# Moving the relative-bias table of a two-layer decoder step from the shared K/V stage to the output gate stage

## The chip, the cores and the metric

The kernel runs on one core of a Trainium2 chip. The metric is the device time of one execution in microseconds (us). The core has five engines that run their own instruction lists side by side: TensorE (PE in the profile) multiplies matrices, VectorE (DVE), ScalarE (ACT) and GpSimd (POOL) work on tiles, SyncE (SP) here only issues DMA transfers. They wait for each other through semaphores.

## What is computed

One inference step of a decoder with two layers, for 512 prompt tokens and 8 x 4 sample tokens of width 1024, in f32. The part that matters here is the bias of the second layer's attention: a table `rel_bias` of 32 buckets by 16 heads is looked up by the distance between query and key, and added to the scores.

```python
h = h + gl[:, :D] * sigmoid(gl[:, D:])          # layer 0: state space layer, then the output gate (GLU)
h = h + conv_ffn(h)                             # up, causal convolution, down
h = h + (p @ w_ple_in) * sigmoid(rms(h) @ w_ple_gate)
k, v = rms(s @ w_k), s @ w_v                    # shared K/V from the residual stream
q = rms(xn @ w_q)                               # layer 1: window attention
bias = rel_bias[t5_bucket(max(d, 0))]           # d = query position - key position
s = where(0 <= d <= 128, q @ k.T / 8 + bias, -inf)
```

Then layer 1 has its own convolution FFN and its own per-layer embedding.

## The kernel before, in words

Weights are used in strips of 128 output columns. For each strip SyncE issues a load into one of two halves of the buffer RAW, GpSimd splits it into a high and a low part in one of two halves of SPL (lines 532 to 535), and TensorE makes three products per 128 rows of the input, twice for two halves of the tokens (`product`, line 694). A strip with 1024 input rows is 48 products. The chain of semaphores is fixed: SyncE issues the load of a strip when GpSimd has done the split of the strip two before it (`split_done`, line 380 in `stream`); GpSimd splits when the load is in and TensorE has done the strip two before (`strip_done`); TensorE starts a strip when its split is done. The order of strips is one list for the whole kernel: output gate 16 ("glu"), up projection 44, down projection 16 (two loads per output), per-layer embedding 8 ("ple"), K and V 4, Q 8, and then layer 1's.

The output gate stage takes strips in pairs: one of the gate half, to which ScalarE applies the sigmoid (`gate`), and one of the value half, which VectorE multiplies in and adds to the residual H. Strips are counted from 0 here, in the order of use.

The bias table is made after layer 0. ScalarE loads the 33 x 16 table RB and the one-hot matrix OHB (lines 1355, 1356) at the end of the down projection, VectorE sets RB's last row to a large negative number (line 1866), and TensorE multiplies the two into `MI[0:16, 0, 0:384]` (line 855) ahead of the K projection: for every head, one row over all distances. ScalarE copies it to RBR and writes it to DRAM (`bias_rows`, line 1365), 128 times for each of the 16 heads, 3 MB, so that a read with a row length one shorter gives each query its own shift of the row. SyncE, between its loads for the query projection, waits for that write (`rows_out`, inside the first turn of the loop over 8 strips of w_q), reads 2 MB of it back as BIAS (line 438), and reads four small pieces of SBT per strip (line 440). VectorE uses BIAS when the attention scores come (line 1926).

A DMA engine is not an engine of the list above: all transfers, from SyncE's queue (q1 in the views) and from ScalarE's queue (q10), run on the same 16 DMA engines.

RBR, RB and OHB lie in memory that is free only in the attention part; the tiles at the start of that region hold the state space layer's data up to the output gate.

Of the kernel before, what the change touches and what calls it, by code (L numbers as in the profile page):

```python
# [18 lines left out]
F32 = mybir.dt.float32  # L19
# [6 lines left out]
P = 128  # L26
# [9 lines left out]
NBLK = SEQ // STEPS  # L36
# [3 lines left out]
PAIRS = 32  # L40
# [12 lines left out]
NBUCK = 32  # L53
MAXD = 128
PLE = 256
SLOT = 11
EPS = 1e-6
NEG = -1.0e30
BW = 384
# [3 lines left out]
C_ID, C_OH, C_BM, C_SEL, C_W = 0, 128, 128 + BW, 164 + BW, 292 + BW  # L63
# [39 lines left out]
class Chain:  # L103
# [5 lines left out]
    def link(self, ins):  # L109
        self.k += 1  # L110
        ins.then_inc(self.sem, 1)
        at = self.base + self.k
        self.eng.wait_ge(self.sem, at if self.i is None else self.i * self.per + at)
# [11 lines left out]
def build(nc, x_prompt, x_sample, state_ssm_re, state_ssm_im, state_ffn_conv, cache_k_win, cache_v_win,  # L125
# [5 lines left out]
    with ExitStack() as ctx:  # L131
# [23 lines left out]
        def sem(name):  # L155
            name, _ = shared(name)
            if name not in sems:
                sems[name] = ctx.enter_context(nc.semaphore(name))
            return sems[name]
# [20 lines left out]
        perm = Region(base)  # L180
# [74 lines left out]
        fst = Region(perm.at)  # L255
# [4 lines left out]
        HSMP = yst("HSMP", [P, KC, 32])  # L260
        FSO = nc.alloc_sbuf_tensor_at("FSO", [PAIRS, 2, P], F32, offset=xs_at)
        VSO = nc.alloc_sbuf_tensor_at("VSO", [P, 2, 2, P], F32, offset=xs_at + 1024)
        PST = nc.alloc_sbuf_tensor_at("PST", [P, 5, PLE], F32, offset=fst.at + 32)

        at = Region(perm.at)
# [5 lines left out]
        KTP = at("KTP", [P, KVH * HD])  # L272
        KCT = at("KCT", [P, 2, NSEQ, WIN])
        VCS = at("VCS", [P, NSEQ, KVH * HD])
        RBR = at("RBR", [16, BW])
        RB = at("RB", [NBUCK + 1, 16])
        OHB = at("OHB", [NBUCK + 1, BW])
        BM = at("BM", [P, 32 + RQ])
        SNK = at("SNK", [P, 16])
        SNKS = at("SNKS", [P, KVH])  # L280
# [39 lines left out]

        def strip_of(name, n):
            return n + first[name]

        block = ctx.enter_context(nc.Block())
        outs = [0]
# [4 lines left out]
        def _(sp):  # L330
# [84 lines left out]
            stream("up0", up_parts(0))  # L415
            stream("down0", down_parts(0))
            stream("ple0", ple_parts(0))
            flat = bias_rows.rearrange("h a n -> h (a n)")

            def window(h0, h1, rows, cols):  # L420

                v = flat[h0:h1, 127:127 + rows * (BW - 1)].rearrange("h (t s) -> h t s", s=BW - 1)
                return v[:, :, 0:cols]

            for s in range(4):
                sp.wait_ge(sem("split_done"), strip_of("kv", s) - 1)
                sp.dma_start(RAW[:, s % 2, 0:KC, :], columns((w_k, w_v)[s // 2], (s % 2) * P)).then_inc(LOAD[s % 2], 64)
# [1 line left out]
            for s in range(8):  # L429
                p2, r = s // 4, s % 4  # L430
                sp.wait_ge(sem("split_done"), strip_of("q", s) - 1)
                for a in range(2):
                    sp.dma_start(RAW[:, s % 2, 0:KC, HD * a:HD * a + HD],
                                 columns(w_q[0], (8 * p2 + 4 * a + r) * HD, HD)).then_inc(LOAD[s % 2], 32)
                if s == 0:

                    sp.wait_ge(sem("rows_out"), 16)
                    sp.dma_start(BIAS[:], window(0, 16, P, 256).rearrange("h t s -> t h s")).then_inc(sem("bias_in"), 16)
                for k in range(KVH):
                    sp.dma_start(SBT[16 * s:16 * s + 16, k, :], window(RQ * k, RQ * k + RQ, STEPS, WIN + STEPS)).then_inc(sem("sbt_in"), 16)  # L440

# [106 lines left out]
        def _(pe):  # L548
# [153 lines left out]
            def glu(i, ready=None, free=True, between=(None, None)):  # L702
                for u in range(2):
                    if between[u]:
                        between[u](0)
                    strip("glu", i, u)
                    if free:
                        pe.wait_ge(sem("glu_taken%d" % u), i + before("glu_taken%d" % u))
                    product(u, acc(u), KC, 0, NH, NL, True, True, ready=ready if u == 0 else None).then_inc(sem("strip_done"), 1)
# [2 lines left out]
            pe.wait_ge(sem("v_taken"), KC)  # L712
            glu(0, ready="z_split", free=False)
            glu(1)
            pe.wait_ge(sem("y_taken"), KC)
            with pe.Fori(2, KC - 1) as i:
                glu(i)

            def turn_past(l):

                name = "up%d" % l
                pe.wait_ge(sem("cst_in%d" % l), 48 + before("cst_in%d" % l))
                if l == 0:
                    pe.wait_ge(sem("fs_out"), 1)
                for c in range(2 * FC):
                    turn(MI[:, c // FC, 16 * (c % FC):16 * (c % FC) + 16], CST[:, P * c:P * c + P], 16)
                for c in range(2):
                    last = turn(MI[:, c, 16 * FC:16 * FC + 32], PST[0:32, 4, P * c:P * c + P], 32)
                last.then_inc(sem("cs_turned%d" % l), 1)
# [119 lines left out]
            ple(0)  # L849

            pe.wait_ge(sem("rb_dma"), 32)
            pe.wait_ge(sem("rb_mask"), 1)
            pe.wait_ge(sem("n3_h"), KC + before("n3_h"))
            mm(MI[0:16, 0, 0:BW], RB[:], OHB[:], start=True, stop=True).then_inc(sem("rb_made"), 1)

            def head_sums(n):
# [5 lines left out]

            def turn_tokens():

                pe.wait_ge(sem("rb_done"), 1)
                pe.wait_ge(sem("head_done"), 2)
                for b in range(4):
                    if b >= 2:  # L870
                        pe.wait_ge(sem("tok_done"), b - 1)
                    for c in range(2):
                        last = turn(MI[:, b % 2, P * c:P * c + P],
                                    VT[:, c, HT * (b // 2) + P * (b % 2):HT * (b // 2) + P * (b % 2) + P], P)
                    last.then_inc(sem("tok_made"), 1)
                pe.wait_ge(sem("tok_done"), 3)
                for c in range(2):
                    last = turn(MI[:, 0, P * c:P * c + P], KN[:, c, SEQ - P:SEQ], P)
                last.then_inc(sem("tok_made"), 1)
                pe.wait_ge(sem("tok_done"), 4)  # L880
                for c in range(2):
                    turn(MI[0:32, 1, P * c:P * c + P], KN[:, c, SEQ:NTOK], P)
                    last = turn(MI[0:32, 1, 256 + P * c:256 + P * c + P], VTS[:, c, :], P)
                last.then_inc(sem("tok_made"), 1)
# [155 lines left out]
        def _(act):  # L1040
            chain = Chain(act, sem("act_chain"))
            A = nc.scalar.activation
            def copy(out, in_, **kw):
                return A(out, in_, ACT.Copy, **kw)  # L1044
# [134 lines left out]
            def load_ffn(l):  # L1179

                c = sem("cst_in%d" % l)
                act.dma_start(CST[:], state_ffn_conv[l].rearrange("b k n -> (b k) n")).then_inc(c, 16)
                act.dma_start(PST[:, 0:4, :], p_prompt[l, 0].rearrange("(b p) d -> p b d", p=P)).then_inc(c, 16)
                act.dma_start(PST[0:32, 4, :], p_sample[l].rearrange("b t d -> (b t) d")).then_inc(c, 16)

            act.wait_ge(sem("fs_ready"), 1)
            load_ffn(0)

            def gate(i):
                act.wait_ge(sem("strip_done"), i * 2 + 1)

                act.wait_ge(sem("glu_taken1"), i)
                A(halves(SG), acc(0), ACT.Sigmoid, bias=VEC[:, bass.ds(i + (V_BGLU + KC), 1)]).then_inc(sem("glu_taken0"), 1)
# [3 lines left out]
            A(halves(SG), acc(0), ACT.Sigmoid, bias=VEC[:, V_BGLU + KC:V_BGLU + KC + 1]).then_inc(sem("glu_taken0"), 1)  # L1199
            square("n1", 0, H[:, 0, :], True)  # L1200
            gate(1)
            with act.Fori(2, KC - 1) as i:
                square("n1", i - 1, H[:, i - 1, :])
                gate(i)
# [97 lines left out]
            def ple(l):  # L1302
# [46 lines left out]
                else:  # L1349
                    take_result(KC - 1, 1)  # L1350
                    send(KC // 2 - 1)

            up(0)
            down(0)
            act.dma_start(RB[0:NBUCK, :], rel_bias).then_inc(sem("rb_dma"), 16)
            act.dma_start(OHB[:], consts[0:NBUCK + 1, C_OH:C_OH + BW]).then_inc(sem("rb_dma"), 16)
            act.dma_start(BM[:], consts[:, C_BM:C_BM + 32 + RQ]).then_inc(sem("snk_in"), 16)
            with nc.allow_non_contiguous_dma(reason="a few small vectors"):
                act.dma_start(SNK[:], sinks.to_broadcast([P, 16])).then_inc(sem("snk_in"), 16)
            act.dma_start(VCS[:], cache_v_win.rearrange("b s k d -> s b (k d)")).then_inc(sem("vc_in"), 16)  # L1360
            ple(0)
            act.wait_ge(sem("rb_made"), 1)
            copy(RBR[:], MI[0:16, 0, 0:BW]).then_inc(sem("rb_done"), 1)
            act.wait_ge(sem("rb_done"), 1)
            act.dma_start(bias_rows, RBR[:].unsqueeze(1).to_broadcast([16, P, BW])).then_inc(sem("rows_out"), 16)

            root("n3")
# [114 lines left out]
        def _(dve):  # L1483
# [208 lines left out]
            def rest(f):  # L1692

                dve.wait_ge(sem("z_high"), f + 1)
                T(NL[:, f, :], ZT, NH[:, f, :].bitcast(F32), S_).then_inc(sem("z_split"), 1)
# [8 lines left out]
            for r in range(2):  # L1704
                link(T(tv[0], H0[:, 0], a4[r], M_))
                link(T(tv[1], H0[:, 1], a4[1 - r], M_))
                link(T(tv[0], tv[0], tv[1], (S_, A_)[r]))
                last = T(VSM[:, r], VSM[:, r], tv[0], A_)
                if r:
                    last.then_inc(sem("fs_ready"), 1)  # L1710
                else:
                    link(last)
            rest(KC - 1)

# [146 lines left out]
            up(0)  # L1862
            add_chunks("down0", "n2", 2, V_GPLE)

            dve.wait_ge(sem("strip_done"), first["ple0"])
            nc.vector.memset(RB[NBUCK:NBUCK + 1, :], NEG).then_inc(sem("rb_mask"), 1)
            ple(0)

# [134 lines left out]
```

## Time and profile before

| | |
|---|---|
| median of 3 runs | 1591.77 us (1591.69 to 1592.13) |
| the profiled execution, its own time | 1593.32 us |
| its span, first to last instruction | 1591.5 us |
| mean granted clock of TensorE over the span | 0.937 |
| TensorE busy | 1420.8 us, 89% of the span |
| GpSimd busy | 798.1 us, 50% |
| VectorE busy | 831.2 us, 52% |
| ScalarE busy | 471.1 us, 30% |

Times in the views count from the start of the span. A row of a timeline has the start, the duration, the engine, the line of the kernel, the operation, and what it writes and reads; in square brackets stands the engine's idle time before it and what ended that. "SPq" and "ACTq" are transfers issued by SyncE and ScalarE: the duration there is that of issuing, not of moving the data; rows that follow each other with the same line are merged, with their count. The chain of waits goes back from the last instruction to whatever released it, so that its pieces add up to the span.

### The profile page before, as it was taken

The page shows a single profiled execution, that of the slowest core. Times are in us where ns is not written, and L with a number is a line of the kernel's source. Part 1 is how long each engine was busy: PE and PEld are TensorE (multiplying, and loading weights), DVE is VectorE, ACT ScalarE, POOL GpSimd, SP SyncE. Part 2 cuts the span into 40 slices and gives each one's busy share as a digit, 9 for nine tenths or more (in the row PEclk, how much of TensorE's full clock was granted, in tenths as well). Part 3 has the DMA queues.
Part 4 walks back from the last instruction along what each step waited for, and adds up shares of the span by engine and source line. Part 5 has one row for each costly group of instructions (what it writes and reads, how often), then busy time and mean ns, then how long its engine had stood idle before and what let it go on. Part 6 is the DMA issues. An engine that isn't in the chain of part 4 may idle for free.

```text
span 1591.5 us, 30052 instructions
## 1 busy us (share of the span) xinstructions
PE 1420.8 (89%) x11338; PEld 1349.7 (85%) x11338; DVE 831.2 (52%) x1421; ACT 471.1 (30%) x1024; POOL 798.1 (50%) x671
## 2 busy tenths in 40 slices
PE   3257679989999999999987989788999999999998
PEld 2146569989999999999986845578999999999998
DVE  7988862345555552133674678225555555413244
ACT  2136431133433332101140257312333333211011
POOL 4899106636556565455533400025556556645543
PEclk9668889989999999999998979679999999999999
DMA  5000113222323323323267410012232323332231
GB/s 124 6 24 16 41 21 103 80 60 87 92 80 92 91 85 97 96 80 106 83 92 162 119 50 1 0 44 84 69 86 86 92 80 91 101 89 84 87 96 59
DMA packets 235456, 120.88 MB, mean 76 GB/s; under 512 B 34075, under 2 KB 234350, under 8 KB 235322
## 3 DMA queue, kind: packets, MB, share of 16 engines
q1 hardware_dynamic: 226022, 109.41, 24.3%
q10 hardware_dynamic: 9364, 10.49, 3.6%
q8 instruction: 50, 0.82, 0.2%
q14 instruction: 20, 0.16, 0.0%
HBM read 110.84 MB, written 8.84 MB: 75 GB/s over the span
## 4 chain that ended last, share of the span: by engine, by line
PE 78%; DVE 4%; issue 2%; DMA 2%; ACT 1%; POOL 1%; ACTq 0%; DVEq 0%; SPq 0%; POOLq 0%
PE ACC L694 51%; PE MI L694 10%; PE SS L694 8%; PE MI L553 2%; DMA RAW<-in_w_q_dram 2%; PE SS L942 1%; PE ACC L920 1%; PE MI L982 1%; DVE WK L1877 1%; DVE PB L1926 1%; DVE PB L1939 0%; PE SS L662 0%; PE SS L1011 0%; POOL SPL L535 0%; PE SS L667 0%
## 5 line engine op out<-in xcount | busy, mean ns | idle before, releaser
L694 PE MATMUL ACC<-NH,SPL 128*128 128x272 f32 x2816 | 487.1, 293 | 14.3 <-DVE NL L1491 9.6
L535 POOL TENSOR_TENSOR SPL<-RAW,SPL 128x1024 fp32r<-128x1024 f32 (+2 forms) x172 | 451.2, 2623 | 14.3
L694 PEld LDWEIGHTS ACC<-NH,SPL 128*128 128x128 f32 x2816 | 408.1, 192 | 16.6 <-issue 10.9
L532 POOL TENSOR_TENSOR TIC<-EPSB 128x1 f32<-128x1 f32 x172 | 35.1, 204 | 726.8 <-PE ACC L694 545.3
L694 PE MATMUL ACC<-NL,SPL 128*128 128x272 f32 x1408 | 294.7, 291 | 0.0
L694 PE MATMUL ACC<-AH,SPL 128*128 128x272 f32 x1408 | 237.6, 289 | 0.0
L694 PEld LDWEIGHTS ACC<-NL,SPL 128*128 128x128 f32 x1408 | 225.5, 192 | 0.0
L694 PEld LDWEIGHTS ACC<-AH,SPL 128*128 128x128 f32 x1408 | 198.9, 188 | 0.2
L533 POOL TENSOR_SCALAR SPL<-RAW 128x1024 fp32r<-128x1024 f32 (+2 forms) x172 | 194.6, 1131 | 0.0
L694 PE MATMUL ACC<-AL,SPL 128*128 128x272 f32 x704 | 145.3, 287 | 0.0
L1491 DVE SCALAR_TENSOR_TENSOR ACC<-WK,CP,ACC 128x560 f32<-128x560 f32 x88 | 70.9, 806 | 97.9 <-ACT ACC L1044 91.5
L694 PE MATMUL MI<-NH,SPL 128*128 128x272 f32 x704 | 120.6, 288 | 0.0
L694 PE MATMUL SS<-NH,SPL 128*128 128x272 f32 x704 | 120.6, 288 | 0.0
L1815 DVE TENSOR_TENSOR H<-ACC,H 128x544 f32 (+1 forms) x24 | 17.4, 724 | 195.2 <-PE ACC L694 195.2
L694 PEld LDWEIGHTS ACC<-AL,SPL 128*128 128x128 f32 x704 | 111.0, 188 | 0.0
L694 PEld LDWEIGHTS MI<-NH,SPL 128*128 128x128 f32 x704 | 100.5, 189 | 0.0
L694 PEld LDWEIGHTS SS<-NH,SPL 128*128 128x128 f32 x704 | 100.5, 188 | 0.0
L1491 DVE SCALAR_TENSOR_TENSOR NL<-H,VEC,NH (+1 forms) x40 | 65.9, 1689 | 30.9 <-ACT NH L1285 29.4
L694 PE MATMUL SS<-NL,SPL 128*128 128x272 f32 x352 | 72.6, 288 | 0.0
L694 PE MATMUL MI<-NL,SPL 128*128 128x272 f32 x352 | 72.6, 288 | 0.0
L1741 DVE TENSOR_TENSOR TT<-TT,WK 128x544 f32<-128x544 f32 x40 | 49.0, 1225 | 18.5 <-ACT WK L1055 18.5
L1285 ACT ACTIVATE NH<-H,VEC (+1 forms) x16 | 12.0, 752 | 156.5 <-DVE H L1815 151.5
(310 smaller groups left out, 2081.1 us busy)
## 6 DMA issues: line engine op xcount, KB each, us to landing
RAW<-in_w_up_dram SPq DMA_DIRECT2D x88, 512.0 KB
RAW<-in_w_down_dram SPq DMA_DIRECT2D x32, 704.0 KB
RAW<-in_w_glu_dram SPq DMA_DIRECT2D x16, 512.0 KB
RAW<-in_w_ple_gate_dram SPq DMA_DIRECT2D x16, 512.0 KB
RAW<-in_w_q_dram SPq DMA_DIRECT2D x16, 256.0 KB
RAW<-in_w_o_dram SPq DMA_DIRECT2D x32, 128.0 KB
bias_rows<-RBR ACTq DMA_DIRECT2D x1, 3072.0 KB, 34.4
UZ<-U SPq DMA_DIRECT2D x128, 17.0 KB, 1.8
```

Source lines behind the costliest of these rows:

```text
L532: PIN.tensor_tensor(TIC[:], EPSB[:], EPSB[:], ALU.add)
L533: PIN.tensor_scalar(hi, RAW[:, u, 0:kt, :], 1.0, 1.0, ALU.mult, ALU.mult).then_inc(sem("high_done"), 1)
L535: PIN.tensor_tensor(lo, RAW[:, u, 0:kt, :], hi.bitcast(F32), ALU.subtract).then_inc(sem("split_done"), 1)
L553: return tr(out, in_, IDN[0:rows, 0:rows])
L694: last = mm(out[:, h, :], SPL[:, u, w, w0 + k, :], x[:, k0 + k, HT * h:HT * h + HT], start=start and k == 0 and n == 0, stop=stop and k == ...
L920: last = mm(S[:, g % 2, r, k0:256], QN[rows, 4 * p2 + r, tok:tok + P], KN[rows, p2, P * (n - 1) + k0:P * (n + 1)], start=True, stop=True, ...
L942: last = mm(SS[rows, g % 2, :], VTOK[:, n - 1 + kb, HD * kv:HD * kv + HD], PTR[:, g % 2, kb, :], start=kb == kbs[0], stop=kb == 1, skip_gr ...
L982: mm(MI[:, 0, P * kv + 16 * b:P * kv + 16 * b + 16], KCT[rows, p2, b, :], QN[rows, 4 * p2:4 * p2 + 4, t0:t0 + STEPS], start=True, stop=Tru ...
L1491: return nc.vector.scalar_tensor_tensor(out=out, in0=in0, scalar=scalar, in1=in1, op0=op0, op1=op1)
L1741: T(SQS[:], SQS[:], SQ, A_).then_inc(sem(name + "_summed"), 1)
L1815: T(halves(H[:, i * 2 + u, :]), acc(u), halves(H[:, i * 2 + u, :]), A_).then_inc(sem(norm + "_h"), 1)
L1877: link(nc.vector.reciprocal(SG, SG))
```

## The change

The table is built in the output gate stage. ScalarE loads RB and OHB right after the three loads for the convolution state and the prompt embedding; VectorE sets the mask row before its last piece of the gate's input; TensorE's product stands between the second and the third pair of gate strips; ScalarE copies it and issues the 3 MB write between the gates of pair 1 and pair 2. ScalarE waits for the end of the write before the up projection. The 2 MB read of BIAS moves from SyncE's queue to ScalarE's, at the end of the down projection, ahead of the loads that already stood there (BM, SNK, VCS). SyncE keeps its wait for `rows_out` and its reads of SBT. RBR, RB and OHB move to memory behind PST, which is free once the state space layer is done. The sizes of all transfers and operations stay as they are.

```diff
         FSO = nc.alloc_sbuf_tensor_at("FSO", [PAIRS, 2, P], F32, offset=xs_at)
         VSO = nc.alloc_sbuf_tensor_at("VSO", [P, 2, 2, P], F32, offset=xs_at + 1024)
-        PST = nc.alloc_sbuf_tensor_at("PST", [P, 5, PLE], F32, offset=fst.at + 32)
+        fst.at += 32
+        PST = fst("PST", [P, 5, PLE])
+
+        RBR = fst("RBR", [16, BW])
+        RB = fst("RB", [NBUCK + 1, 16])
+        OHB = fst("OHB", [NBUCK + 1, BW])
+        assert fst.at <= perm.at + 2 * PAIRS * NBLK * 4
...
-        RBR = at("RBR", [16, BW])
-        RB = at("RB", [NBUCK + 1, 16])
-        OHB = at("OHB", [NBUCK + 1, BW])
...
                 if s == 0:
-
                     sp.wait_ge(sem("rows_out"), 16)
-                    sp.dma_start(BIAS[:], window(0, 16, P, 256).rearrange("h t s -> t h s")).then_inc(sem("bias_in"), 16)
                 for k in range(KVH):
                     sp.dma_start(SBT[16 * s:16 * s + 16, k, :], window(RQ * k, RQ * k + RQ, STEPS, WIN + STEPS)).then_inc(sem("sbt_in"), 16)
...
             glu(0, ready="z_split", free=False)
             glu(1)
+            pe.wait_ge(sem("rb_dma"), 32)
+            pe.wait_ge(sem("rb_mask"), 1)
+            pe.wait_ge(sem("fs_out"), 1)
+            mm(MI[0:16, 0, 0:BW], RB[:], OHB[:], start=True, stop=True).then_inc(sem("rb_made"), 1)
             pe.wait_ge(sem("y_taken"), KC)
             with pe.Fori(2, KC - 1) as i:
                 glu(i)
...
                 if l == 0:
-                    pe.wait_ge(sem("fs_out"), 1)
+                    pe.wait_ge(sem("rb_done"), 1)
...
             ple(0)
-            pe.wait_ge(sem("rb_dma"), 32)
-            pe.wait_ge(sem("rb_mask"), 1)
             pe.wait_ge(sem("n3_h"), KC + before("n3_h"))
-            mm(MI[0:16, 0, 0:BW], RB[:], OHB[:], start=True, stop=True).then_inc(sem("rb_made"), 1)
...
             def turn_tokens():
-                pe.wait_ge(sem("rb_done"), 1)
                 pe.wait_ge(sem("head_done"), 2)
...
             act.wait_ge(sem("fs_ready"), 1)
             load_ffn(0)
+            act.dma_start(RB[0:NBUCK, :], rel_bias).then_inc(sem("rb_dma"), 16)
+            act.dma_start(OHB[:], consts[0:NBUCK + 1, C_OH:C_OH + BW]).then_inc(sem("rb_dma"), 16)
...
             square("n1", 0, H[:, 0, :], True)
             gate(1)
+            act.wait_ge(sem("rb_made"), 1)
+            copy(RBR[:], MI[0:16, 0, 0:BW]).then_inc(sem("rb_done"), 1)
+            act.wait_ge(sem("rb_done"), 1)
+            act.dma_start(bias_rows, RBR[:].unsqueeze(1).to_broadcast([16, P, BW])).then_inc(sem("rows_out"), 16)
             with act.Fori(2, KC - 1) as i:
                 square("n1", i - 1, H[:, i - 1, :])
                 gate(i)
...
+            act.wait_ge(sem("rows_out"), 16)
             up(0)
             down(0)
-            act.dma_start(RB[0:NBUCK, :], rel_bias).then_inc(sem("rb_dma"), 16)
-            act.dma_start(OHB[:], consts[0:NBUCK + 1, C_OH:C_OH + BW]).then_inc(sem("rb_dma"), 16)
+            act.dma_start(BIAS[:], window(0, 16, P, 256).rearrange("h t s -> t h s")).then_inc(sem("bias_in"), 16)
             act.dma_start(BM[:], consts[:, C_BM:C_BM + 32 + RQ]).then_inc(sem("snk_in"), 16)
...
             ple(0)
-            act.wait_ge(sem("rb_made"), 1)
-            copy(RBR[:], MI[0:16, 0, 0:BW]).then_inc(sem("rb_done"), 1)
-            act.wait_ge(sem("rb_done"), 1)
-            act.dma_start(bias_rows, RBR[:].unsqueeze(1).to_broadcast([16, P, BW])).then_inc(sem("rows_out"), 16)
...
                     link(last)
+            nc.vector.memset(RB[NBUCK:NBUCK + 1, :], NEG).then_inc(sem("rb_mask"), 1)
             rest(KC - 1)
...
-            dve.wait_ge(sem("strip_done"), first["ple0"])
-            nc.vector.memset(RB[NBUCK:NBUCK + 1, :], NEG).then_inc(sem("rb_mask"), 1)
             ple(0)
```

## Rows read from the trace of the kernel before

**Rows 1.** The page, chain that ended last: share of the span by engine.
```profile
PE 78%; DVE 4%; issue 2%; DMA 2%; ACT 1%; POOL 1%; ACTq 0%; DVEq 0%; SPq 0%; POOLq 0%
```

**Rows 2.** The chain of waits in the output gate stage: start, us, what.
```profile
229.35 84.19 PE ACC L694 x672
```

**Rows 3.** The chain of waits in the query projection.
```profile
823.22 24.26 DMA RAW<-in_w_q_dram
```

**Rows 4.** Timeline of SyncE, 790 to 935 us.
```profile
822.78 5.14 SPq L433 DMA_DIRECT2D RAW<-in_w_q_dram  x2
846.25 0.38 SPq L438 DMA_DIRECT2D BIAS<-bias_rows  x1
...
850.65 2.09 SPq L433 DMA_DIRECT2D RAW<-in_w_q_dram  x2
```

**Rows 5.** Timeline of TensorE, 802 to 935 us.
```profile
808.76 1.04 PE L855 MATMUL MI<-OHB,RB 33*16 33x384 f32 x2 [4.51 <-DVE H L1842]
810.03 0.79 PE L694 MATMUL ACC<-NH,SPL 128*128 128x272 f32 x2 [0.23 <-DVE NL L1491]
...
851.30 0.82 PE L694 MATMUL ACC<-XQH,SPL 128*128 128x272 f32 x2 [10.81 <-POOL SPL L535]
...
861.08 0.52 PE L694 MATMUL ACC<-XQH,SPL 128*128 128x272 f32 x2 [0.96 <-POOL SPL L535]
```

**Rows 6.** Timeline of GpSimd, the start of the first query strip's split.
```profile
847.62 0.19 POOL L532 TENSOR_TENSOR TIC<-EPSB 128x1 f32<-128x1 f32 x1 [17.53 <-DMA RAW<-in_w_q_dram]
```

**Rows 7.** Timeline of ScalarE, the copy and the issue of the write.
```profile
811.33 0.46 ACT L1044 ACTIVATE RBR<-MI 16x384 f32<-16x384 f32 x1
811.83 0.68 ACTq L1365 DMA_DIRECT2D bias_rows<-RBR  x1
```

**Rows 8.** DMA issues over the span: queue, form, count, KB, us from issue to landing.
```profile
bias_rows<-RBR ACTq DMA_DIRECT2D x1, 3072.0 KB, 34.4
...
BIAS<-bias_rows SPq DMA_DIRECT2D x1, 2048.0 KB, 8.6
...
VCS<-in_cache_v_win_dram ACTq DMA_DIRECT2D x1, 1024.0 KB, 6.0
```

**Rows 9.** DMA queues, 822.8 to 836.8 us: packets, MB, share of 16 engines.
```profile
q10 hardware_dynamic: 888, 1.36, 90.3%
q1 hardware_dynamic: 1, 0.00, 0.0%
```

**Rows 10.** DMA queues, 836.8 to 844 us.
```profile
q10 hardware_dynamic: 454, 0.70, 90.1%
q1 hardware_dynamic: 426, 0.11, 6.7%
```

**Rows 11.** Timeline of SyncE, a load of the per-layer embedding's strips.
```profile
746.48 0.39 SPq L380 DMA_DIRECT2D RAW<-in_w_ple_gate_dram  x1
```

**Rows 12.** DMA queues, 746.5 to 749 us (the only queue that moved packets).
```profile
q10 hardware_dynamic: 787, 0.77, 100.5%
```

**Rows 13.** Timeline of VectorE, 790 to 935 us: operands of the query strips.
```profile
826.65 8.20 DVE L1491 SCALAR_TENSOR_TENSOR XQL<-H,VEC,XQH  x8
...
839.05 0.72 DVE L1891 TENSOR_TENSOR VT<-ACC,RSTD 128x544 f32<-128x544 f32 x1
```

**Rows 14.** Timeline of ScalarE, the output gate stage, second square.
```profile
255.56 0.66 ACT L1055 ACTIVATE WK<-H 128x544 f32 x1 [7.40 <-DVE H L1722]
```

**Rows 15.** Timeline of ScalarE, the first load at the end of the down projection.
```profile
743.09 0.33 ACTq L1355 DMA_DIRECT2D RB<-in_rel_bias_dram  x1
```

**Rows 16.** Timeline of GpSimd, the split that uses the load of rows 11.
```profile
759.20 0.41 POOL L532 TENSOR_TENSOR TIC<-EPSB 128x1 f32<-128x1 f32 x1 [3.34 <-PE MI L694]
```

**Rows 17.** Timeline of SyncE, 256 to 260 us: the load of gate strip 7.
```profile
257.76 0.39 SPq L380 DMA_DIRECT2D RAW<-in_w_glu_dram  x1
```

**Rows 18.** Timeline of GpSimd, the start of gate strip 7's split.
```profile
265.58 0.19 POOL L532 TENSOR_TENSOR TIC<-EPSB 128x1 f32<-128x1 f32 x1 [2.41 <-PE ACC L694]
```

**Rows 19.** Busy time by stretch: us, PE, PEld, DVE, ACT, POOL, PEclk, DMA share, GB/s.
```profile
851.30:857.00 5.70, 5.70 (x25) 5.70 (x26) 0.00 (x0) 0.00 (x0) 0.00 (x0) 0.50 1.08 266
```

More of the change, by code:

```diff
@@ L322, in strip_of, with window @@
             return n + first[name]
+        flat = bias_rows.rearrange("h a n -> h (a n)")
+        def window(h0, h1, rows, cols):
+            v = flat[h0:h1, 127:127 + rows * (BW - 1)].rearrange("h (t s) -> h t s", s=BW - 1)
+            return v[:, :, 0:cols]
         block = ctx.enter_context(nc.Block())
@@ L417, in _ @@
             stream("ple0", ple_parts(0))
[L418 to L423, printed above, removed]
             for s in range(4):
```

## The prediction

> **What bounds the kernel now.** I read the page first, for the share of each engine in the chain that ended last: TensorE holds 78% of it, DMA 2% [rows 1]. So a change pays only where TensorE stands still, and costs wherever it makes TensorE stand still. Then I read the chain of waits in the two stretches that the change touches. In the output gate stage TensorE runs 672 products, 14 strips of 48, in 84.19 us without a gap [rows 2]: a strip is 6.01 us, and strip 7 (counted from 0) starts at 313.54 - 7 x 6.01 = 271.4. There is nothing to win there; the stage can only be kept as it is or broken. In the query projection the chain leaves TensorE for one piece, 24.26 us of a w_q load [rows 3].
>
> SyncE's own list says why [rows 4]: the first w_q load goes out at 822.78, then the queue waits for the table's rows to be in DRAM, issues the 2 MB read of BIAS at 846.25, and only after it and four small reads comes the second w_q load, at 850.65. TensorE stands still 10.81 us before the first query strip (851.30 - 10.81 = 840.49) and 0.96 us before the second, which starts at 861.08 [rows 5]. GpSimd, which splits every strip, starts on the first one at 847.62 after 17.53 us of waiting for the load [rows 6].
>
> What the load was behind is the 3 MB write of bias_rows that ScalarE issues at 811.83, right after its copy of 0.46 us [rows 7], and which takes 34.4 us to land [rows 8]. The view of the DMA queues shows more than sharing. From 822.8 to 836.8 the write's queue moves 888 packets and SyncE's queue one, though the w_q load had been issued [rows 9]. Then, from 836.8 to 844, the two go packet by packet, 454 to 426 [rows 10]. So a load issued behind this write gets nothing until the write is nearly all handed out. A second place agrees: the w_ple_gate load issued at 746.48 [rows 11] moves nothing from 746.5 to 749 while the 1 MB read of VCS runs on ScalarE's queue [rows 12].
>
> **The gain, in the query projection.** The write, BIAS and the wait for rows_out leave this stretch. With nothing before it the first w_q load, 512 KB, needs less than BIAS with its four times as many bytes, 8.6 us [rows 8]: it is in by 822.78 + 8.6 = 831.4. GpSimd may split into the buffer when the strip two before is done, one strip before 840.49, at 834.4 or earlier; a split costs 851.30 - 847.62 = 3.7 us, so it is ready by 838.1. The other operands: the XQL pieces end at 826.65 + 8.20 = 834.85, and the accumulator is free when VT is taken, 839.05 + 0.72 = 839.8 [rows 13]. All of it lies before 840.49, the last by 0.7 us, so the first query strip follows without a gap, runs 6.0 us at full clock, and the second starts at 846.5 instead of 861.08: **-14.6 us**. From there on the same instructions follow at the same distances. If VectorE's work slips by up to 1.5 us under the earlier split, the gain is 13.1; nothing found makes it larger. SyncE keeps its four small SBT reads between the loads, now without a wait in front; they are as cheap as the later ones.
>
> **The table's product.** Two passes, 1.04 us [rows 5], leave the start of the K projection. They win nothing: the next product waited another 0.23 us for VectorE's NL piece, which is late next [rows 5]. In the gate stage the same 1.04 us stand on TensorE's gapless path, between strips 3 and 4. If nothing else happened, that would be the whole price of the move; I keep it in the start time of what follows.
>
> **Edits that cost nothing.** The memset of the mask row, the two small loads RB and OHB (issued after the three loads of the convolution state and prompt, before ScalarE's first sigmoid), the copy and the write's issue on ScalarE. ScalarE idles 7.40 us before the square that follows [rows 14]; copy and issue are 0.46 + 0.68 us and come after strip 3, so that square slips by about half a microsecond and its reader has a strip's time left. The wait for rows_out ahead of the up projection is long over by then (the write ends before 295), and fs_out was done earlier. If that cover were gone, the price would be their sum, some 2 us.
>
> **BIAS at the end of the down projection.** It takes the place of the RB load, at 743.1 [rows 15]; behind it come VCS and the small ones. By their landings, 8.6 and 6.0 us [rows 8], they are in by 743.1 + 14.6 = 757.7. By the pattern above the w_ple load issued at 746.48 waits behind them [rows 11]; GpSimd takes it at 759.20 [rows 16]. I cost it at nothing, by that 1.5 us: the last packets of VCS and of this load can share the time. If the load comes wholly after them, its 640 KB take 640/1024 of VCS's 6.0 us, 3.8, and TensorE may stand 2.3 us longer, which stays as upper end.
>
> **The write in the gate stage: the price.** Here the loads are issued in step with GpSimd's splits. The one for strip 7 goes out at 257.76, and GpSimd takes it at 265.58, when strip 5 is done [rows 17, 18]. Strip 3 ends at 313.54 - 10 x 6.01 = 253.4; with the product and the copy the write is issued at 253.4 + 1.04 + 0.5 = 255.0, 2.8 us ahead of that load. I lay the pattern of [rows 9, 10] over it, in distances from the write's issue at 811.83 [rows 7]: first packet of the load after 25 us, at 280.0; the write landed after 34.4 us, at 289.4; the load complete, split, and TensorE running after 851.30 - 811.83 = 39.5 us, at 294.5. The load here has half as many packets as the two w_q ones, each twice as long, so I allow 0.5 us less: 294.0. Strip 7 would have started at 271.4: **+22.6 us**, the product included. The load of strip 8 stands behind it in the same queue and is in before strip 7 is done, so the stall is one. Nothing later gives this back, since the stage is TensorE's from end to end.
>
> **Sum:** 22.6 + 2.8 - 14.6 = +10.8 us. The profiled execution has a span of 1591.5 and a time of its own of 1593.3; the median of the runs shown, 1591.8, stands 0.3 above that span, so I add to the median and predict **1602.6**. Own range: without the clock term 1599.8; with the 2.3 of BIAS and 1.5 less gain 1606.4.
>
> **Rivals.** *A, the queues share from the start.* The Trainium skill states such a rule, on the page "DMA: Bandwidth & Descriptors", section "Queues, rings and completion order": each DMA engine takes turns between the queues with work, packet by packet. By that rule the time would be A's, about 1596; this trace agrees with it only from 836.8 on [rows 10] and not in the 14 us before [rows 9]. As a mechanism of this kernel, from the rates of [rows 10] (59 and 63 packets per us): a glu load has 1024 packets (128 partitions x 8), so strip 7's takes 1024/59 = 17.4 us from 257.76 on, TensorE resumes 3.7 later at 278.9, 7.5 late; strip 8's load shares with the write until that ends, near 289.4, and is in at 290, TensorE resumes at 293.7 against 277.4, 16.3 late; one clock loss of 2.8 on top: 19.1 - 14.6 = +4.5, 1596.3. Against it: the 888 to 1 packets. For it: the gate loads are 512 B pieces in one request, the w_q ones 256 B in two.
>
> *B, the write is covered and the change wins.* It decides at one place: the load of strip 7 must be complete by 265.58 + 2.3 (a strip of 6.0 less a split of 3.7), some 10 us after its issue at 257.76. Then only the 1.04 us of product remain: 1591.5 + 1.04 - 14.6, with the run's 0.3 some 1578.2. For it: the DMA engines have room in the stage and two strips of loads are held ahead. Against it: this needs the load to pass a write that let a load wait 24 us [rows 3].
>
> *C, the gain is not there or a second collision comes.* If the w_ple load also comes too late, or the query strips find another late operand, 2 to 5 us are added to the forecast: about 1606. The margin of 0.7 us at VT [rows 13] speaks for it, the idle queues against.
>
> **How the numbers follow.** Forecast 0.67, A 0.14, C 0.08, B 0.11. A measurement of this kernel can tell 0.2% (3.2 us, so 1588.6 to 1595.0) from no change. Forecast, C and most of A lie above: slower 0.85. B lies below: faster 0.11. A with a shorter stall would fall inside: same 0.04. The range takes the forecast's own ends and C, down to A with an edge of 1.3: 1595.0 to 1607.0, which leaves out B.
>
> **What would show it.** Right: in the gate stage one stop of TensorE of about 22 us before strip 7, with GpSimd waiting for the w_glu load and SyncE's queue without packets for more than 20 us beside the write; half clock after it; two and more query strips in a row with no wait for w_q. Wrong: two shorter stops and alternating packets would be A; no stop, B; a wait of GpSimd for w_ple_gate near the end of the down projection, or of TensorE in front of the query strips, C. If the write itself takes far less than 34 us beside the glu loads, the price is mis-sized.

## The result, and the profile after

The changed kernel takes 1600.20 us (median of 5 runs, 1599.63 to 1602.77), the kernel before 1591.87 beside it (1591.69 to 1593.90). The ratio is 1.0049 with a 95% interval of 1.0037 to 1.0061: slower, with the whole interval above 1. The profiled execution has a span of 1597.9 us and a time of its own of 1599.63, so its span is 6.4 us above the one of before; the medians stand 8.3 apart.

The page's chain by engine has hardly moved against [rows 1], and shows only that the DMA share has gone and "issue" has grown:

```profile
PE 78%; DVE 4%; issue 3%; ACT 2%; ACTq 0%; POOL 0%; DVEq 0%; POOLq 0%
```

A whole-span share can't show a loss in one stage and a gain in another, so the two stages are read one by one. First the chain of waits of the changed kernel in the output gate stage, which answers to the single row of [rows 2] (start, us, what):

```profile
228.91 24.06 PE ACC L695 x192
252.97 0.74 PE MI L719 x2
253.72 12.24 PE ACC L695 x96
...
266.00 22.03 issue
...
289.35 2.35 POOL SPL L536
...
291.74 44.55 PE ACC L695 x336
336.28 2.97 PE MI L554 x46
339.25 6.20 PE ACC L695 x48
```

Four strips, the table's product (0.74 us), two strips, and then the chain leaves TensorE. Strip 6 still runs beside it, and strip 7 starts at 291.74. Without the change it would have started 7 strips after the stage's beginning, at 228.91 + 42.10 = 271.01: 20.7 us late, the product included. The last seven strips take 44.55 us where seven strips of [rows 2] take 42.10. Together the stage is 23.2 us longer. GpSimd's timeline names what it waited for, and the timelines of ScalarE and SyncE when the write and the load of strip 7 were issued:

```profile
288.06 0.19 POOL L533 TENSOR_TENSOR TIC<-EPSB 128x1 f32<-128x1 f32 x1 [24.37 <-DMA RAW<-in_w_glu_dram]
```

```profile
253.76 0.48 ACT L1045 ACTIVATE RBR<-MI 16x384 f32<-16x384 f32 x1 [6.03 <-PE MI L719]
254.27 0.68 ACTq L1208 DMA_DIRECT2D bias_rows<-RBR  x1
```

```profile
257.31 0.39 SPq L390 DMA_DIRECT2D RAW<-in_w_glu_dram  x1
```

The view of the DMA queues (queue, packets, MB, share of the 16 engines) shows that load from its issue to 271, and then from 271 to 287:

```profile
q10 hardware_dynamic: 889, 1.37, 91.8%
q1 hardware_dynamic: 1, 0.00, 0.0%
...
q10 hardware_dynamic: 1023, 1.57, 90.6%
q1 hardware_dynamic: 996, 0.51, 10.5%
```

The first pair is almost [rows 9] again: 889 to 1 here, 888 to 1 there. The second pair, one to one, lasts until the load is in.

The other side is the query projection. The chain of waits there, in place of the 24.26 us of [rows 3], and GpSimd's first two splits of query strips, in place of [rows 6]:

```profile
831.70 8.16 PE ACC L695 x48
...
855.37 18.09 PE ACC L695 x144
```

```profile
854.54 0.57 POOL L533 TENSOR_TENSOR TIC<-EPSB 128x1 f32<-128x1 f32 x1 [3.55 <-PE ACC L695]
...
861.53 0.19 POOL L533 TENSOR_TENSOR TIC<-EPSB 128x1 f32<-128x1 f32 x1 [2.40 <-PE ACC L695]
```

144 products without a gap are the last V strip and the first two query strips, and GpSimd waits for TensorE, no longer for w_q. The second query strip starts at 855.37 + 2 x 6.03 = 867.4. At the start of the K projection the changed kernel is 831.70 - 810.03 = 21.7 us behind [rows 5], at the second query strip 867.4 - 861.08 = 6.3: the gain is 15.3 us.

So 23.2 were lost and 15.3 won, 7.9; the span differs by 6.4. Most of the rest is in the strip after the gate stage, which took 7.75 us in the kernel before and takes 6.20 now. The windows over that strip (span, PE and the others, then the granted clock, DMA share, GB/s) give the reason, first the kernel before, then the changed one:

```profile
316.50:324.30 7.80, 7.80 (x51) 7.80 (x51) 2.07 (x3) 0.94 (x3) 1.19 (x1) 0.78 0.25 70
```

```profile
339.20:345.50 6.30, 6.30 (x51) 6.30 (x51) 2.12 (x3) 0.94 (x3) 1.25 (x1) 1.00 0.30 87
```

The strip of before had the granted clock fall to 0.78 on average, the new one runs at full clock, and 1.55 us come back. They go with the long stop. The same strip took 7.73 to 7.75 us in the kernel before and in every run below without a long stop or a write in pieces, 7.75 to 8.87 in the three with the write in pieces, and 6.20 and 6.21 in the two with the 22 us stop, the changed kernel and the one with BIAS back on SyncE. Why the clock holds there is not shown.

The landings of the moved transfers (DMA issues, last column us from issue to landing), in place of [rows 8]:

```profile
bias_rows<-RBR ACTq DMA_DIRECT2D x1, 3072.0 KB, 33.7
...
BIAS<-bias_rows ACTq DMA_DIRECT2D x1, 2048.0 KB, 9.5
...
VCS<-in_cache_v_win_dram ACTq DMA_DIRECT2D x1, 1024.0 KB, 11.4
```

### The profile page after: what moved, and what is told of

The parts are those of the page before. It is cut to its first block, busy times and chain, and to the rows that moved or that the text cites. A ratio compares the mean times of both kernels' runs of the same rounds, so it can differ in the third digit from the quotient of the medians.

```text
span 1597.9 us, 30052 instructions
## 1 busy us (share of the span) xinstructions
PE 1414.5 (89%) x11338; PEld 1344.3 (84%) x11338; DVE 831.7 (52%) x1421; ACT 471.1 (29%) x1024; POOL 797.4 (50%) x671
## 4 chain that ended last, share of the span: by engine, by line
PE 78%; DVE 4%; issue 3%; ACT 2%; ACTq 0%; POOL 0%; DVEq 0%; POOLq 0%
PE ACC L695 52%; PE MI L695 9%; PE SS L695 8%; PE MI L554 2%; PE SS L943 1%; PE ACC L921 1%; PE MI L983 1%; DVE WK L1880 1%; DVE PB L1929 1%; PE SS L864 0%; DVE PB L1942 0%; PE SS L1012 0%; DVE RSTD L1632 0%; PE SS L663 0%; DVE NL L1495 0%
## 5 line engine op out<-in xcount | busy, mean ns | idle before, releaser
L663 PE MATMUL SS<-U,KM 128*128 128x136 f32 x160 | 31.2, 332 | 31.6 <-issue 31.6
## 6 DMA issues: line engine op xcount, KB each, us to landing
bias_rows<-RBR ACTq DMA_DIRECT2D x1, 3072.0 KB, 33.7
```

What stands on the lines that cost most here:

```text
L663: mm(Y[:, i, 0:NCOL], KM[:, par, i - j, :], U[:, f, NCOL * j:NCOL * j + NCOL], start=j == 0, stop=False, skip_group_check=True)
```

## The experiments

Two theories stood at the start. One: the whole price is the write, which stands in front of a load in a stage where TensorE has no slack, and BIAS's new place is worth nothing. The rival: BIAS on ScalarE's queue, or the product among the gate strips, holds a part of the loss. All ratios are against the kernel before on the same chip.

**A short write in the changed kernel.** This kernel leaves out 120 of the 128 copies of each head's row, and the shift with which BIAS is read.

```diff
-            act.dma_start(bias_rows, RBR[:].unsqueeze(1).to_broadcast([16, P, BW])).then_inc(sem("rows_out"), 16)
+            act.dma_start(bias_rows[:, 0:8, :], RBR[:].unsqueeze(1).to_broadcast([16, 8, BW])).then_inc(sem("rows_out"), 16)
...
-            act.dma_start(BIAS[:], window(0, 16, P, 256).rearrange("h t s -> t h s")).then_inc(sem("bias_in"), 16)
+            act.dma_start(BIAS[:], flat[:, 127:383].unsqueeze(0).to_broadcast([P, 16, 256])).then_inc(sem("bias_in"), 16)
```

> The changed kernel, but each head's row is written to DRAM 8 times instead of 128 (192 KB instead of 3 MB), and BIAS, still 2 MB, is read from the first of them for every query; 120 of 128 copies and the shift of the rows are left out. If the whole loss lies in the 3 MB write standing in front of the weight loads of the output gate stage, TensorE's stop before gate strip 7 (about 20 us) goes, and the time is that of the kernel before less the gain in the query projection (15) plus the product (0.7): 1576 to 1579 us. If the loss came from the earlier product, the two small loads or the moved BIAS read, it stays near 1600.

Measured: 1579.49 us, ratio 0.9916 (0.9899 to 0.9932). Its chain of waits in the gate stage:

```profile
231.37 24.05 PE ACC L695 x192
255.42 0.75 PE MI L719 x2
256.17 60.34 PE ACC L695 x480
```

Fourteen strips and the product without a gap; the short write lands after 3.2 us. The time is half a microsecond above the expected range. The product stays where the change put it, and BIAS still has its 2 MB on ScalarE's queue. So the write, and not its companions, makes the 20 us.

**BIAS back on SyncE, the rest as changed.**

```diff
                     sp.wait_ge(sem("rows_out"), 16)
+                    sp.dma_start(BIAS[:], window(0, 16, P, 256).rearrange("h t s -> t h s")).then_inc(sem("bias_in"), 16)
...
             down(0)
-            act.dma_start(BIAS[:], window(0, 16, P, 256).rearrange("h t s -> t h s")).then_inc(sem("bias_in"), 16)
```

> The changed kernel with the BIAS read put back on SyncE's queue between the first two w_q loads; table and write stay in the gate stage. My theory: the write was what held the query projection up, so a 2 MB read alone, 6 to 9 us and in front of a load that has about 10 us, costs nothing: 1600 us, within 0.1% of the changed kernel. Rival: the move of BIAS carries part of the gain, then the query projection stops again before its second strip and the time is 1604 to 1608.

Measured: 1599.08 us, ratio 1.0044 (1.0027 to 1.0061), level with the change. The read of 2 MB stands in SyncE's list right behind a w_q load, and the query strips still follow without a gap (SyncE's timeline, then the chain of waits):

```profile
844.41 0.71 SPq L440 DMA_DIRECT2D BIAS<-bias_rows  x1
```

```profile
855.06 18.08 PE ACC L696 x144
```

BIAS's place is worth nothing either way. What held the first query strip up in the kernel before was the write alone.

**The write in pieces.** These runs ask what lets a waiting load in. If it is a number of packets, smaller packets let it in sooner. Four requests, each with a quarter of every row, in packets of 384 B instead of 1536:

```diff
...
-            act.dma_start(bias_rows, RBR[:].unsqueeze(1).to_broadcast([16, P, BW])).then_inc(sem("rows_out"), 16)
+            for part in range(4):
+                act.dma_start(bias_rows[:, :, 96 * part:96 * part + 96], RBR[:, 96 * part:96 * part + 96].unsqueeze(1).to_broadcast([16, P, 96])).then_inc(sem("rows_out"), 16)
...
```

The two waits for `rows_out` count to 64 instead of 16, as they do in every run with four requests (32 with two).

> The changed kernel with the 3 MB write as four transfers of a quarter row each: the same bytes in pieces of 384 B instead of 1536 B, four times as many packets. Theory 1 (a load waits for a fixed number of packets, some 52 per DMA engine, that stand ready in front of it, then the two queues take turns packet by packet): if a packet's time goes with its bytes (0.057 us), the first packet of strip 7's load comes 3 to 4 us after its issue instead of 13.5, the load takes 5 to 6 us, and TensorE stops for 0 to 3 us: 1577 to 1581. Theory 2, the one of my prediction (the load waits until the write is nearly handed out): as the changed kernel, first packet 13 us or more after issue, 1598 to 1602. If a small packet costs nearly as much time as a large one, the write takes over 60 us and the time is above 1605.

Measured: 1598.57 us, ratio 1.0042 (1.0028 to 1.0057), far above the 1577 to 1581 expected. The load did come in early. Its queue, from its issue at 257.30 to 263.8 and from there to 266:

```profile
q10 hardware_dynamic: 1560, 0.60, 81.6%
...
q1 hardware_dynamic: 1025, 0.52, 78.0%
q10 hardware_dynamic: 352, 0.13, 30.3%
```

But something else was late. ScalarE's timeline:

```profile
254.26 22.72 ACTq L1209 DMA_DIRECT2D bias_rows<-RBR  x4
277.34 0.66 ACT L1056 ACTIVATE WK<-H 128x544 f32 x1 [23.11 <-issue]
```

Four requests in a row hold ScalarE's own list for 22.72 us. The sigmoid that empties TensorE's accumulator stands behind them, and TensorE resumes at 278.75 after 12.82 us of waiting for it. A wait for a load was exchanged for a wait for ScalarE: the expected time fell to a wait that I hadn't priced.

**Two requests with half a row each**, packets of 768 B:

```diff
...
-            act.dma_start(bias_rows, RBR[:].unsqueeze(1).to_broadcast([16, P, BW])).then_inc(sem("rows_out"), 16)
+            for part in range(2):
+                act.dma_start(bias_rows[:, :, 192 * part:192 * part + 192], RBR[:, 192 * part:192 * part + 192].unsqueeze(1).to_broadcast([16, P, 192])).then_inc(sem("rows_out"), 16)
...
```

> As the run with quarter pieces, but two transfers of half a row: 768 B pieces. Theory 1: first packet of strip 7's load 6 to 7 us after its issue, the load takes about 9 us beside the write, so three strips in a row come late by some 6, 1 and 3 us: 1586 to 1592. Theory 2: 1598 to 1602, first packet 13 us or more after issue. If the queues took turns from the start, the first packet would come within 1 us, in this run and in the changed kernel alike.

Measured: 1594.50 us (10 runs), ratio 1.0013 (1.0003 to 1.0023), between what the theories expected. The load is issued at 258.82 and moves its first packet near 271; the queues from 258.8 to 271 and from there to 278.5, and GpSimd's two waits:

```profile
q10 hardware_dynamic: 1543, 1.19, 87.3%
...
q10 hardware_dynamic: 936, 0.71, 82.6%
q1 hardware_dynamic: 874, 0.45, 19.8%
```

```profile
280.71 0.20 POOL L533 TENSOR_TENSOR TIC<-EPSB 128x1 f32<-128x1 f32 x1 [15.16 <-DMA RAW<-in_w_glu_dram]
289.21 0.20 POOL L533 TENSOR_TENSOR TIC<-EPSB 128x1 f32<-128x1 f32 x1 [4.88 <-DMA RAW<-in_w_glu_dram]
```

1543 packets went ahead, not 889, so no fixed count of packets lets a load in; in time (12 against 14 us) and bytes (1.19 against 1.37 MB) the two are nearer, and a run below tells these two apart. Part of the gain here comes after 271: packets of 768 B leave more room to the load beside them (874 packets in 7.5 us, 117 per us, against 996 in 16, 62 per us).

**The same write from 128 partitions.** The source RBR has 16 partitions, one for each head. Here TensorE's product makes eight copies of each row, so that RBR has 128 partitions and each writes 16 copies. Bytes and packet size stay.

```diff
-        RBR = fst("RBR", [16, BW])
+        RBR = fst("RBR", [P, BW])
+        RBX = fst("RBX", [NBUCK + 1, P])
...
-            mm(MI[0:16, 0, 0:BW], RB[:], OHB[:], start=True, stop=True).then_inc(sem("rb_made"), 1)
+            mm(MI[:, 0, 0:BW], RBX[:], OHB[:], start=True, stop=True).then_inc(sem("rb_made"), 1)
...
-            act.dma_start(bias_rows, RBR[:].unsqueeze(1).to_broadcast([16, P, BW])).then_inc(sem("rows_out"), 16)
+            act.dma_start(bias_rows.rearrange("h (c r) n -> (h c) r n", r=16), RBR[:].unsqueeze(1).to_broadcast([P, 16, BW])).then_inc(sem("rows_out"), 16)
...
+            cp(RBX[:].rearrange("p (h c) -> p h c", c=8), RB[:].unsqueeze(2).to_broadcast([NBUCK + 1, 16, 8])).then_inc(sem("rb_mask"), 1)
```

In the changed kernel:

> The changed kernel, but the table's rows are made in 128 partitions (every head's row eight times; VectorE widens the 33 x 16 table to 33 x 128 with one copy), so that the 3 MB write reads 128 partitions instead of 16; pieces stay 1536 B, bytes and place the same. If the write is slow because its source lies in 16 partitions, it lands in 9 to 16 us instead of 33.7, some 1.2 MB in front of strip 7's load are gone in 4 to 6 us, and TensorE stops for 0 to 3 us in the gate stage: 1577 to 1582. If DRAM or the piece size sets its pace, it lands in 30 us or more and the time stays at 1598 to 1602.

And in the kernel before, with everything else where it was:

> The kernel before with that same edit alone: table, write and BIAS stay where they were. If the write lands in 9 to 16 us, it is over by 828, the first w_q load comes in time or a few us late, BIAS goes out by 830 in front of the second w_q load as in the run with BIAS on SyncE's queue: 1576 to 1583. If the place and not the length of the write were what counts, the query projection still stops and the time is 1588 to 1592.

Measured: 1581.09 us, ratio 0.9931 (0.9913 to 0.9948), in the changed kernel; 1577.16, ratio 0.9912 (0.9892 to 0.9931), in the kernel before. The landings of the write, first in the changed kernel, then in the one before:

```profile
bias_rows<-RBR ACTq DMA_DIRECT2D x1, 3072.0 KB, 13.1
```

```profile
bias_rows<-RBR ACTq DMA_DIRECT2D x1, 3072.0 KB, 10.2
```

3.15 MB in 34.4 us are 91 GB/s, in 10.2 us 308. The Trainium skill, on the page "SBUF — State Buffer", section "Door 1: The DMA port swizzle", says that DMA bandwidth depends on how many of the memory's 16 ports the partitions reach; by its table partitions 0 to 15 reach four. A quarter of the ports and 0.30 of the rate agree, though no run here looked at a port.

The two intervals overlap, so both kernels were run again, to see whether the move itself is worth anything once the write is fast. In the two texts that follow, "short write" means this write from 128 partitions, with all its bytes:

> The kernel before with the short write alone, the same edit as e6, now with more rounds. If the move to the gate stage is worth nothing once the write is short, this one is the faster of the two by 1 to 3 us: it has no product in the gapless gate stage and no load that comes late there. Expected 1576 to 1579.

> The changed kernel with the short write, the same edit as e5, with more rounds and beside e8. By the theory that the move is worth nothing: 1 to 3 us above e8, the product of 0.8 us and the late strip in the gate stage. By the rival that the move has a worth of its own, the query projection freed of BIAS as well: level with e8 or below it. Expected 1578 to 1582.

Measured: 1576.32 us, ratio 0.9896 (0.9881 to 0.9912), for the kernel before with the write from 128 partitions; 1581.60, ratio 0.9929 (0.9915 to 0.9942), for the changed one. The intervals no longer meet: the move costs some 5 us, more than the 1 to 3 expected. The chain of waits in the gate stage, the kernel before with the write from 128 partitions first:

```profile
229.75 84.19 PE ACC L695 x672
```

```profile
230.55 24.06 PE ACC L696 x192
254.61 0.84 PE MI L720 x2
255.45 12.24 PE ACC L696 x96
...
273.78 42.35 PE ACC L696 x336
```

The second starts 0.8 us later (over all the runs the stage starts between 228.76 and 231.37, so this need not be the move) and takes 85.58 us to the end of its 14 strips, 1.4 more: the product and about half a microsecond. Its load of strip 7 came in the nick of time, with TensorE idle for next to nothing, which is rival B's condition nearly met. Of the remaining 2.7 us of the spans' 4.9, 0.73 is a gap of TensorE in the up projection, which the next section explains; the rest comes in small pieces and is not traced. The kernel before with the write from 128 partitions is the fastest of all, some 16 us under the kernel before in both pairs of runs.

In the run of the changed one the load of strip 7 is issued at 258.95, and the queues up to 263.2, just ahead of its first packets, show the write alone:

```profile
q10 hardware_dynamic: 991, 1.52, 103.0%
```

The 16 DMA engines are about as busy as with the slow write (103.0% by the view, 91.8% there), so the slow write was not one that left engines idle: each of its packets held an engine about three times as long (an estimate from packets, share and time: 0.23 us against 0.07). And the load was let in after 4.3 us instead of 13.7, behind nearly the same bytes. So it is no fixed time that a load waits.

**Quarter writes, one behind each of four gates.** The requests of the first piece experiment, but issued one at a time (`part` issues one), so that they can't hold ScalarE's list.

```diff
...
-            with act.Fori(2, KC - 1) as i:
+            part(0)
+            for i in range(2, KC - 1):
                 square("n1", i - 1, H[:, i - 1, :])
                 gate(i)
+                if i < 5:
+                    part(i - 1)
...
```

> The changed kernel with the write in four requests of a quarter row as in the run with quarter pieces, but issued one after each of four gates, 12 us apart, instead of back to back. Theory 3 (a load waits for the request in front of it, up to some 1.2 MB, and is let in where a request ends; back to back the requests blocked ScalarE's own list for 22 us, and the sigmoid came late): each load waits at most 8 us, ScalarE is free again at once, TensorE stops for 0 to 5 us in all: 1577 to 1584. If loads wait for the whole of what has been issued, or for a number of packets, the stops stay and the time is above 1590.

Measured: 1583.50 us, ratio 0.9939 (0.9915 to 0.9963). Each request takes 0.56 to 0.68 us of ScalarE's list, and GpSimd's waits for loads have shrunk from 24.37 us to

```profile
269.42 0.19 POOL L533 TENSOR_TENSOR TIC<-EPSB 128x1 f32<-128x1 f32 x1 [4.23 <-DMA RAW<-in_w_glu_dram]
276.64 0.19 POOL L533 TENSOR_TENSOR TIC<-EPSB 128x1 f32<-128x1 f32 x1 [3.20 <-DMA RAW<-in_w_glu_dram]
...
299.28 0.20 POOL L533 TENSOR_TENSOR TIC<-EPSB 128x1 f32<-128x1 f32 x1 [2.45 <-DMA RAW<-in_w_glu_dram]
```

So the same slow source is bearable if the request in front of a load is small: this confirms from the other side that the price is the time a load spends behind one request.

## Why the prediction was right, and where a step was not

The time, 1600.2, lies 2.4 under the forecast of 1602.6 and inside the range, and the mechanism is the forecast's: one stop before strip 7, half clock after it, gapless query strips. Step by step:

- *The gain, 14.6.* It came out as 15.3. Both query strips follow the last V strip without a gap, which is what the sum took. The 0.7 beyond it lies in the first K strip: up to the sum behind it, it takes 8.80 us in the kernel before (810.03 to 818.83) and 8.00 here (831.70 to 839.70), at a mean granted clock of 0.66 and 0.73. The two runs of the kernel before with the write from 128 partitions have 8.80 and 7.28 us for it, so it differs by more between two runs of one kernel and need not be the move's.
- *The product, 1.04.* It took 0.74 us between strips 3 and 4. That nothing is won for it ahead of K held: the K projection still starts when VectorE's NL piece is done.
- *Edits that cost nothing.* True of the copy and the write's issue: the square behind them ran at 255.31, and no one waited for it. The wait for rows_out ahead of the up projection was over long before, as the sum had it, and yet something changed at that place. ScalarE needs a table load (ACT_TABLE_LOAD, 1.28 us) ahead of the square root of the norm. In the kernel before it does that while it waits for TensorE's sum; in the changed kernel only after the sum, and TensorE gets a gap in the up projection (ScalarE's timeline of before, then ScalarE's and TensorE's of the changed kernel):

```profile
337.34 1.28 ACT L1062 ACT_TABLE_LOAD   x1
```

```profile
366.38 1.28 ACT L1063 ACT_TABLE_LOAD   x1 [7.86 <-PE SS L602]
```

```profile
385.06 0.51 PE L695 MATMUL ACC<-NH,SPL 128*128 128x272 f32 x2 [0.72 <-DVE AL L1805]
```

All eight kernels with the added wait have the late table load and a gap of 0.72 to 0.74 us; the three without it have neither. No run takes out the wait alone, so that it is the wait that moves the table load is likely, not shown.
- *BIAS at the end of the down projection, nothing.* Right, and shown by the run with BIAS back on SyncE. GpSimd takes the w_ple load at 780.87 after waiting for TensorE, although VCS now lands after 11.4 us instead of 6.0.
- *The stop, 22.6.* It was 20.7. The sum was close, but its inner step failed: "a load issued behind this write gets nothing until the write is nearly all handed out", hence a first packet 25 us after the write's issue. It came at 271, 16.7 after the write and 13.7 after the load's own issue, and the sign I had set, SyncE's queue without packets for more than 20 us, was not met. [Rows 9] say the same when the wait is counted from the load: issued at 822.78, first packet at 836.8, 14.0 us, with about a quarter of the write's packets still to come (556 of 2064). I had counted from the wrong end. [Rows 12] were weak support: the load of [rows 17], with nothing in front, has moved 45 packets by 259, 1.2 us after its issue, so 2.5 us hold little of a wait. In the kernel before the load was issued 11 us after the write, here 3.0. So the load got in some 9 us sooner than I said; but then the write still had half of its bytes left, and the one-to-one sharing made the load take 16 us instead of the 10 that my sum left to it. The two errors nearly cancelled, so the closeness of this term is luck. They need not have.
- *The clock, 2.8.* The seven strips after the stop took 2.45 us more than at full clock. The windows of the changed kernel from the stop on show the granted clock at 0.63, 0.50, 0.56 and 1.00; 0.50 is 1.2 GHz and 1.00 is 2.4:

```profile
272.00:288.00 16.00, 0.00 (x0) 0.00 (x0) 0.00 (x0) 0.71 (x1) 0.00 (x0) 0.63 1.02 141
...
291.70:294.00 2.30, 2.26 (x10) 2.27 (x11) 0.00 (x0) 0.00 (x0) 2.22 (x3) 0.50 0.25 70
294.00:297.00 3.00, 3.00 (x16) 3.00 (x16) 0.00 (x0) 0.00 (x0) 1.29 (x1) 0.56 0.48 140
297.00:300.00 3.00, 3.00 (x26) 3.00 (x25) 0.00 (x0) 0.00 (x0) 0.00 (x0) 1.00 0.54 156
```

- *"Nothing later gives this back".* 1.55 us came back in the strip behind the stage, in the runs with the long stop alone; 0.72 was lost again at the table load.

Of the rivals, A (sharing from the start) fell with the 889 packets to 1, though its sharing sets in afterwards. By the Trainium skill's rule on the page "DMA: Bandwidth & Descriptors", section "Queues, rings and completion order", the engines take turns between the queues packet by packet; the trace agrees from 271 on (1023 to 996), and not in the 13.7 us before. B (covered) didn't happen here; it is what the write from 128 partitions makes of the same place. C had no part in it.

What stays open is the rule by which a waiting load is let in. The runs show that a fixed count of packets does not do it (889 at 1536 B, 1543 at 768 B), nor a fixed time (13.7 and 4.3 us), that 1.19 to 1.52 MB of a large request went ahead after the load's issue, and that the load got in where a small request ended (quarter pieces back to back: 6.5 us after its issue, when the write's queue had moved some 2015 of the 2048 packets of its first request). Where in the chip this is decided no run here can tell.

## What to carry to other kernels

Here a large transfer cost what the small loads behind it cost, in the stage where it stood: before moving one, look for the first load issued after it and at the slack that its reader has, and count that load's wait from the load's own issue. Then ask why the transfer is long at all; here its source of 16 partitions made it three times as long as the same bytes from 128, and mending that won more than any place for it. Cutting the transfer into requests helped fully only where the engine that issues them had nothing urgent behind them.

## What was not expected of the hardware

- Issuing alone can hold up an engine's list: four requests of 768 KB in a row, with packets of 384 B, held ScalarE's for 22.72 us, and the same four issued apart took 0.56 to 0.68 us each. What the issue waits for is not shown.
- The wait of a load behind a large request was nearly the same in two stages, 14.0 us with 888 packets ahead and 13.7 us with 889, with other loads, other lines and other work on the engines.
- From 128 partitions the same write of 3.15 MB landed after 10.2 us ahead of the query strips and after 13.1 us among the gate's loads; from 16 it took 34.4 and 33.7 us in the two places, so that the place made no difference to it.
